# Order of work in the stages' heads of a fused two-block transformer kernel: the second weight unit's low parts ahead of the second token tile's residual, and the first tile's part of a third unit ahead of the second tile's turn

**Trace summary.** The page is one execution under the profiler, slowest core; times in us unless marked ns, Lnnn a source line. Parts: engine busy times, 40 slices in busy tenths (PEclk is TensorE's granted clock), DMA queues, the critical chain, the costliest instruction groups (busy, mean ns, idle before and its releaser), DMA issues.

```text
span 1944.3 us, 25176 instructions
## 1 busy us (share of the span) xinstructions
PE 1886.5 (97%) x10268; PEld 1585.2 (82%) x10297; DVE 1381.2 (71%) x1473; ACT 988.4 (51%) x1143; POOL 92.5 (5%) x117
## 2 busy tenths in 40 slices
PE   7989999999999999999999999999999999999998
PEld 3977878888888688878999788877888899988886
DVE  4889668988987887767546797778776563485444
ACT  3346447777776443354456533344334554654432
POOL 0330100000000100010000000000000100000000
PEclk9989989999999999999999999999999999999999
DMA  9464438999987497756422497857874553235554
GB/s 380 182 251 174 192 145 343 377 347 350 373 347 301 164 353 284 260 195 237 173 88 87 176 365 281 303 192 304 301 289 169 197 193 109 87 130 195 190 180 160
DMA packets 63859, 458.12 MB, mean 236 GB/s; under 512 B 7040, under 2 KB 7296, under 8 KB 8832
## 3 DMA queue, kind: packets, MB, share of 16 engines
q1 hardware_dynamic: 63744, 456.51, 62.2%
HBM read 455.43 MB, written 1.05 MB: 235 GB/s over the span
## 4 chain that ended last, share of the span: by engine, by line
PE 60%; issue 23%; DVE 10%; ACT 3%; DMA 1%; DVEq 1%; POOL 1%; POOLq 0%; SPq 0%; ACTq 0%
PE PS L359 17%; PE PS L361 16%; PE PS L360 16%; DVE wlo L286 3%; DVE acc L332 3%; PE PS L345 1%; ACT whi L280 1%; PE PS L934 1%; DMA ada<-in_ada 1%; PE PS L1301 1%; PE PS L1227 1%; PE PS L1313 1%; PE PS L2101 1%; PE PS L2126 1%; PE PS L552 1%
## 5 line engine op out<-in xcount | busy, mean ns | idle before, releaser
L286 DVE TENSOR_TENSOR wlo<-raw,whi 128x2048 fp32r<-128x2048 f32 x282 | 646.4, 2294 | 302.6 <-ACT whi L280 295.9
L280 ACT ACTIVATE whi<-raw 128x2048 fp32r<-128x2048 f32 x282 | 538.5, 1913 | 387.3 <-PE PS L361 326.0
L359 PE MATMUL PS<-whi,hhi 128*128 128x512 f32 (+1 forms) x1440 | 559.3, 388 | 15.2 <-DVE wlo L286 7.7
L361 PE MATMUL PS<-whi,hlo 128*128 128x512 f32 (+1 forms) x1440 | 549.6, 382 | 0.0
L360 PE MATMUL PS<-wlo,hhi 128*128 128x512 f32 (+1 forms) x1440 | 548.5, 381 | 0.0
L359 PEld LDWEIGHTS PS<-whi,hhi 128*128 128x128 f32 x1440 | 271.9, 189 | 74.2 <-issue 14.3
L361 PEld LDWEIGHTS PS<-whi,hlo 128*128 128x128 f32 x1440 | 271.7, 189 | 53.0
L360 PEld LDWEIGHTS PS<-wlo,hhi 128*128 128x128 f32 x1440 | 272.1, 189 | 48.5
L332 DVE SCALAR_TENSOR_TENSOR acc<-ada,cs,acc 128x512 f32<-128x512 f32 x308 | 240.6, 781 | 11.2 <-DMA ada<-in_ada 2.0
L359 PE MATMUL PS<-whi,zr 128*128 128x512 f32 (+2 forms) x624 | 229.2, 372 | 1.7 <-DVE zr L620 1.7
L361 PE MATMUL PS<-whi,zr 128*128 128x512 f32 (+2 forms) x624 | 224.9, 365 | 0.0
(11 more groups left out here) (413 smaller groups left out, 1996.7 us busy)
## 6 DMA issues: line engine op xcount, KB each, us to landing
raw<-in_stream SPq DMA_DIRECT2D x285, 1024.0 KB, 4.8
ada<-in_ada SPq DMA_DIRECT2D x92, 1024.0 KB, 4.9
ada<-in_stream SPq DMA_DIRECT2D x48, 1024.0 KB, 4.9
raw<-in_ada SPq DMA_DIRECT2D x3, 1024.0 KB, 15.6
xs<-in_x SPq DMA_DIRECT2D x1, 1024.0 KB, 11.6
Z<-in_ada SPq DMA_DIRECT2D x1, 1024.0 KB, 19.5
Z<-in_ctx SPq DMA_DIRECT2D x1, 1024.0 KB, 11.7
masks<-in_masks SPq DMA_DIRECT2D x2, 512.0 KB, 9.9
```

Source lines behind the costliest of these rows:

```text
L280: nc.scalar.activation(whi[:, s], src, ACT.Copy).then_inc(hi_ready, 1)
L286: nc.vector.tensor_tensor(wlo[:, s], src, whi[:, s].bitcast(F32), ALU.subtract).then_inc(lo_ready, 1)
L359: nc.tensor.matmul(out_, ah, bh, start=start, stop=False, skip_group_check=check)
L361: return nc.tensor.matmul(out_, al, bh, start=False, stop=stop, skip_group_check=check)
```

**Old kernel.**

| what | value |
|---|---|
| median of 3 runs | 1941.03 us |
| the profiled execution's own time, and its span | 1946.1 us, 1944.3 us |
| TensorE matmul busy | 1886.5 us, 97% |
| VectorE busy | 1381.2 us, 71% |
| ScalarE busy | 988.4 us, 51% |
| low parts of a streamed unit (L286), VectorE | 282 times, mean 2294 ns |
| high parts of a streamed unit (L280), ScalarE | 282 times, mean 1913 ns |
| residual: product and sum (L507, L509), VectorE | 14 times in this form, 1224 and 1226 ns (medians) |
| chain that ended last, by engine | PE 60%, issue 23%, DVE 10%, ACT 3% |

**Computes.**

```python
for l in range(DEPTH_2):
    n = _modulate(_rms_norm(h, norm_g[l, 0]), sh1, sc1)
    h = h + 0.5 * ga1 * _swiglu(n, ffn_w_in[l, 0], ffn_w_out[l, 0])
    n = _modulate(_rms_norm(h, norm_g[l, 1]), sh2, sc2)
    h = h + ga2 * _token_mixing(n, ...)
    n = _modulate(_rms_norm(h, norm_g[l, 2]), sh3, sc3)
    h = h + 0.5 * ga3 * _swiglu(n, ffn_w_in[l, 1], ffn_w_out[l, 1])
```

**Patch.** In `norm_dve`, the low parts of the unit `c + 1` move from behind t1's residual to in front of it, and the explicit wait for t1's scale factor in front of the unit `c + 2` goes. In `hidden_pe`, in the pass for t0, the product of group 1's first unit moves from behind the transposes of t1 to in front of them.

```diff
@@ hidden_pe
                 gate_up(pe, 0, 1, c0, E0, (t,), lo_at(k, l))
+                gate_up(pe, 1, 0, c0, E0, (t,))
                 if t == 0:
                     norm_pe(pe, N2, k, l, 1, xn, TB)
-                gate_up(pe, 1, 0, c0, E0, (t,))
             gate_up(pe, 1, 1, c0, E0, (0,))
@@ norm_dve
             spread_dve(dve, N, k, l, 0, hhi, hlo, shift, TB, am)
+            conv_lo(dve, c + 1, e)
             residual(dve, N.x_new, 1, y_at[1])
-            conv_lo(dve, c + 1, e)
-            dve.wait_ge(*N.rstd.at(2 * k + 1, l))
             conv_lo(dve, c + 2, e)
             spread_dve(dve, N, k, l, 1, hhi, hlo, shift, TB, am)
```

**Predicted.** The prediction took TensorE, busy for 97% of the span, as the bound: 23.9 us of new holes by length plus 8 us for the low clock behind them gave 1973 us, between 1961 and 1983.

**After the run.** The kernel now needs 1.8% more time.

The kernel became slower. The median of 5 runs with the change is 1977.4 us (1975.37 to 1979.9), beside 1941.03 us before (5 runs, 1939.69 to 1946.87): a ratio of 1.0178 with a 95% interval of 1.0164 to 1.0192. Between the medians that is 36.4 us; the ratio, taken over all the runs, makes some 34.5 us of 1941. The profiled execution has a span of 1978.1 us, against 1944.3 us.

What follows compares the result with a forecast made beforehand.

Steps and rivals of the forecast that it cites:

- The main cause: VectorE, six norm_dve heads: low parts (2.3 us) put first start t1's residual at 1748.4 instead of 1744.96, 3.5 us later.
- The second cause: Feed-forward heads: the third unit's product for t0 (2.7 us) moves before t1's turn, leaving TensorE idle some 2.6 us behind it.
- The lengths of the holes: TensorE, seven heads: idle time from the change, counted by length alone, sums to 23.9 us.
- layer 2's feed-forward heads: Gate's row waits for the later residual (3.5 us), plus idling behind t1's turn: about 5.9 us each, together 11.8.
- the expert head: A serial chain behind t1's later residual: 3.5 us lost.
- the clock behind the new holes: TensorE at clock 0.50 behind six or seven new holes of about 2.33 us or longer: 8 to 11 us, 8 taken.
- Mixing heads: Two heads: t1's scaling moves from 852.43 to 855.9, ending at 857.1 where the turn stood at 854.59: 2.5 us each.
- Layer 1's first feed-forward stage: Its head runs only the new TensorE order and loses the filler alone, partly covered: 1.6 us.
- Layer 1's second: Second feed-forward head: gains an earlier second unit but loses the filler, 2 us lost.
- the argument for a faster kernel: t1's chain has slack; second unit up to 1.2 us earlier ends TensorE's wait in three heads: about 1937 us, chance 0.03.

**Why the prediction was right.**

The prediction was 1973 us, between 1961 and 1983; measured were 1977.4 us, a loss of 36.4 us by the medians (34.5 by the ratio) where 32 were forecast: 24 for the length of new holes in TensorE's work, 8 for the low clock behind them. The main cause of the loss is the later residual of t1, the second tile of 128 tokens. With VectorE's edit alone (the second unit's low parts in front of that residual, and the wait for t1's factor gone) the kernel took 1968.0 us beside 1945.4. Point by point:

- **The main cause: VectorE does t1's residual 3.4 us later, and the heads wait for that residual.** The prediction had 3.5 us, from the end of the second unit's high parts plus 2.3 us of low parts. The traces show 3.4 us. VectorE's edit alone cost 22.7 us, and with it TensorE stood idle for 3.57 us ahead of the gate's row of layer 2's first feed-forward stage, whose matmuls write the banks that the residual reads. The low parts gained little by going first: they began 1.93 instead of 3.17 us after their pair of high parts had begun (last head), and VectorE had to idle 1.11 us for them, at a point where the kernel before was already at the residual.

- **The second cause: the third unit's product for t0 was the work that covered t1's transposes and split.** The prediction had a hole of 2.6 us behind the transposes in the feed-forward heads; it is 2.7 us. With this product alone moved in front of the transposes, and VectorE's order as before, the kernel took 1958.0 us beside 1945.4, or 12.7 us more.

- **The lengths of the holes, 23.9 us in the prediction, hold.** TensorE's idle time grew by 23.8 us in the profiled executions. With matmuls on zeros in the holes, the changed kernel was 1.0126 times the kernel before (1.0108 to 1.0144), which is 24.5 us. For each of layer 2's feed-forward heads the prediction counted 5.9 us, though its two terms, 3.5 and 2.6, make 6.1; with the holes filled these stages were 5.8 us longer. The 3.4 us in the expert head stand in the trace too: t1's scaling by ScalarE started 11.4 us after t0's before (244.98 against 233.57) and 14.8 us after it in the changed kernel (247.70 against 232.89).

- **The term that was mis-sized is the clock behind the new holes.** The prediction said 8 to 11 us and took 8, for six or seven new holes at about 1.6 us each; the matmuls on zeros gave back 10 us (1.0178 against 1.0126). The trace has more holes than were counted, and they cost less each: nine are new or much longer (two ahead of the gate's row, two ahead of the mixing heads' transposes, one ahead of the expert head's, four behind the feed-forward transposes), the clock was low behind eight of them, and 10 us over eight is 1.2 us each. That the sum came near is in part luck: too few holes at too high a price. In the last feed-forward head 16 matmuls for the gate's row took 3.44 us instead of 2.05 us, and the mean granted clock around them was 0.57. Seven matmuls in a window behind the next hole ran at 0.64. The two feed-forward stages of the second layer therefore cost 8.5 and 8.8 us, of which 5.9 us each had been counted as length. The Trainium skill, in "TensorE: Matmul & The Clock Gate", under "What's actually happening", describes two states of the array's clock, 1.2 and 2.4 GHz, the lower being that of an idle array. This case's windows agree: TensorE fell from 1.00 to 0.50 behind a hole of 2.72 us in the kernel with only the third unit's product moved.

- **The smaller stages.** Mixing heads: 2.5 us of length each, which the trace shows as 2.5 us in layer 1 (the transposes start 16.02 us behind t0's scaling instead of 13.56); with the low clock behind a hole of 3.1 us the stages cost 4.1 and 3.7 us. Layer 1's first feed-forward stage: 1.6 us forecast as length; 1.8 us measured with the holes filled, and 3.2 us with the clock. Layer 1's second: 2.0 us forecast, 1.8 us measured. Here the argument for a faster kernel was half true: the wait for the second unit's low parts ahead of TensorE fell from 2.33 to 1.10 us, and the low clock behind it went; but a new wait for the third unit's low parts, 1.58 us, which the prediction did not have, and the hole behind the transposes, 2.73 us, took more than that. The holes there grew by 3.1 us, and the low clock that went gave about 1.6 us back (the prediction's own price for it), so the match of 2.0 and 1.8 us is partly luck.

- **What was not the cause.** The change also dropped a wait ahead of the third unit's low parts. With this wait put back the changed kernel stayed at 1.0179 times the kernel before (1.0153 to 1.0206), as against 1.0178. Two effects hide in this: in single executions the expert and mixing stages were 4.9 us shorter together with the wait, as GpSimd's operation for t1's factor took 0.19 instead of 0.99 us, and layer 1's second feed-forward stage was 6.1 us longer, as the third unit's low parts came later.

What stays open is what the expert stage costs on average. It cost 4.4 us in the profiled execution of the changed kernel and 5.1 us with the holes filled, but 0.1 us with VectorE's edit alone, whose head has the same order of instructions. In the changed kernel and in the one with VectorE's edit alone, the router's sums are read 4.0 and 3.4 us later behind t0's scaling than before. But with VectorE's edit alone TensorE then ran the matmuls that gather the experts' rows at the full clock, where the kernel before had a mean of 0.70: what VectorE makes of them began 31.1 us behind t0's scaling beside 30.9 before, so some 3 us of delay were won back. One execution of each doesn't say how often that stretch is granted the full clock.

**What to carry to other kernels.**

In front of a serial chain, order an engine's work by who waits for it at the end, not by what becomes ready: a 2.3 us preparation put ahead of a 2.5 us residual delayed everything behind the residual by 3.4 us, since 1.1 us of it was spent waiting for the preparation's own input. Work that doesn't depend on a chain is worth its time only inside that chain's latency; pulled ahead of the chain's start, it left a hole of its own length behind here (2.7 us of work, 2.7 us of hole). And count a new hole on TensorE at more than its length: here 24 us of holes cost 34 to 36.

**What the runs showed of the hardware.**

- The clock doesn't follow a hole in a fixed way. Behind 3.56 us the gate's row took 3.35 us in the changed kernel, and behind 3.57 us in the same head 2.05 us with VectorE's edit alone. Of four holes of 2.72 to 2.73 us behind the transposes in the changed kernel, three were followed by a stretch at the lower clock and one, in layer 1's second feed-forward head, was not. These traces give a price for the holes together, about 10 us, and none for a single hole.
- A GpSimd operation on one column (L417) took 0.19 us for t1 when VectorE was idle (the changed kernel with the wait put back), 0.69 us in the kernel before and 0.99 us in the changed one, and in each of the latter it ended within 0.1 us of VectorE's low-parts operation (in the last head at 1749.73 us before, the low parts at 1749.68; after the change both at 1778.2). The Trainium skill, in "SBUF — State Buffer", under "SBUF: two separate sides", says that VectorE with two SBUF inputs and a GpSimd operation that reads SBUF take a shared pair of ports in turn, for a whole instruction. The traces agree, by those three durations and ends.
